# A hybrid decoder layer: attention heads placed between projection blocks, and a split expert product in two passes

### What does this kernel compute?

```python
u = rmsnorm(concat(meta, x), norm1_g)
fq, fk, fv, ff, gq, gk, gv, gr, gz = split(u @ w_in)      # 3x1024, 8, 512, 512, 1024, 1024, 16 columns
# 4 GLA heads (dk 128, dv 256), chunks of 64, b = cumsum(log_sigmoid(gz @ w_gate2 + b_gate) / 16) in a chunk
A = tril((gq * exp(b - b_mid)) @ (gk * exp(b_mid - b)).T)
o = A @ gv + (gq * exp(b)) @ S;  S = exp(b_last) * S + (gk * exp(b_last - b)).T @ gv
o_gla = rmsnorm(o, gla_norm_g) * silu(gr)
# 8 FoX heads (dim 128): causal softmax attention with the bias c_q - c_k, c = cumsum(log_sigmoid(ff + b_f))
o_fox = rmsnorm(softmax(fq @ fk.T * 128**-0.5 + c_q - c_k) @ fv, fox_norm_g)
h = h + concat(o_gla, o_fox) @ w_out
u2 = rmsnorm(h, norm2_g)
# router: best of 4 groups, then the best 2 of its 8 experts; 32 experts, each 2048 -> 512 -> 2048
y = sum_e weight_e * (silu(u2 @ w_gate_e) * (u2 @ w_up_e)) @ w_down_e
out = rmsnorm(h + y, norm_f_g)[meta tokens dropped]
```

### Which lines change?

Two things are done at once.

1. The projection blocks come in the order of the heads: q, k, v of FoX head 0, then of head 1, and so on for eight heads (24 blocks), then the GLA blocks. The loops over blocks are written out. A FoX head's scores, transposes and values follow blocks `FOX_AT[h]` and the two behind it; the GLA heads follow at blocks 36, 38, 40 and 42. The normalised mix is made between blocks as well, the FoX half first, and the output projection takes the FoX half of its rows first. VectorE instead of GpSimd scales the FoX outputs.
2. The split down units are multiplied with one stationary operand of 128 rows (`hs`, hi and lo side by side) in two passes, hi and lo of the weights, instead of three products with 64 rows. The two halves of the result lie in partitions 0 to 63 and 64 to 127 of the PSUM bank: ScalarE copies the upper one to `ylo`, and VectorE adds it to the lower one into `yrow`. Before, ScalarE copied the bank to `yrow`.

```diff
-    GQ, GK, GV, GR = 0, GH, 2 * GH, 2 * GH + GH * VH
-    FQ = GLA_BLOCKS
-    FK, FV = FQ + FH, FQ + 2 * FH
+    FQ, FK, FV = range(3)
+    GQ = 3 * FH
+    GK, GV, GR = GQ + GH, GQ + 2 * GH, GQ + 2 * GH + GH * VH
...
+        FOX_AT = [max(10 + 2 * h, 3 * h + 6) for h in range(FH)]
+        GLA_AT = [36 + 2 * h for h in range(GH)]
...
+            for c in range(U_IN, U_OUT):
+                if c >= 5:
+                    pe.wait_ge(proj_out, c - U_IN - 1)
+                block_unit(c, bank_of(c)[:, 0:L])
...
+                if (h := head_of(c, FOX_AT)) is not None:
+                    fox_scores(h)
+                if (h := head_of(c - 1, FOX_AT)) is not None:
+                    fox_transpose(h)
+                if (h := head_of(c - 2, FOX_AT)) is not None:
+                    fox_values(h)
+                if c in (33, 34):
+                    fox_mix_t(range(4 * (c - 33), 4 * (c - 33) + 4))
+                if (h := head_of(c - 1, GLA_AT)) is not None:
+                    gla_update(h)
+                if (h := head_of(c - 2, GLA_AT)) is not None:
+                    gla_output(h)
+                if (h := head_of(c, GLA_AT)) is not None:
+                    gla_first(h)
+                if c == 47:
+                    gla_mix_t(0)
+                    gla_mix_t(1)
...
-            for s in range(FH + 2):
-                if s < FH:
-                    if s == 0:
-                        pe.wait_ge(st_ready, GH)
-                        pe.wait_ge(o_gout, GH)
-                        pe.wait_ge(v_ready, GH)
-                    fox_scores(s)
-                if 1 <= s <= FH:
-                    fox_transpose(s - 1)
-                if s >= 2:
-                    fox_values(s - 2)
...
-                    o = bank[2 + i][0:SLOTS, :]
-                    pe.matmul(o, hs[:, q, 0:SLOTS], part(hi[g], i % 2, 512), start=(q == 0), stop=False)
-                    pe.matmul(o, hs[:, q, SLOTS:2 * SLOTS], part(hi[g], i % 2, 512), start=False, stop=False)
-                    ins = pe.matmul(o, hs[:, q, 0:SLOTS], part(lo[g], i % 2, 512), start=False, stop=False)
+                    pe.matmul(bank[2 + i][:, :], hs[:, q, :], part(hi[g], i % 2, 512), start=(q == 0), stop=False)
+                    ins = pe.matmul(bank[2 + i][:, :], hs[:, q, :], part(lo[g], i % 2, 512), start=False,
+                                    stop=(q == SPLIT_DOWN - 1))
...
-            def result(n):
-
-                act.wait_ge(native_used, 2 * n + 2)
+            def result_lo(n):
+
+                act.wait_ge(native_used, 2 * n + 1)
                 act.wait_ge(idx_ready, n + 1)
                 for q in range(4):
-                    ins = act.copy(yrow[:, 512 * q:512 * (q + 1)], bank[2 + q][0:SLOTS, :]).then_inc(y_ready, 1)
+                    act.copy(ylo[:, 512 * q:512 * (q + 1)], bank[2 + q][SLOTS:P, :]).then_inc(y_lo_out, 1)
...
+            def result(n):
+
+                dve.wait_ge(native_used, 2 * n + 2)
+                for q in range(4):
+                    dve.wait_ge(y_lo_out, 4 * n + q + 1)
+                    dve.tensor_tensor(yrow[:, 512 * q:512 * (q + 1)], bank[2 + q][0:SLOTS, :],
+                                      ylo[:, 512 * q:512 * (q + 1)], ALU.add).then_inc(y_ready, 1)
...
                     for j in range(8 + SPLIT_DOWN):
                         lo_of(dve, step_unit(j, n))
+                        if j == 1 and later:
+                            result(n - 2)
```

More of the change, by code:

```diff
@@ L146, in hybrid_layer @@
         assert early.at <= keep_resid_end
+        vf = [fox_pv(f"vf{i}", [P, 1 + TT, HD]) for i in range(2)]
+        pt = fox_pv("pt", [P, 3, P])
+        assert fox_pv.at <= early.at
         proj_area = Area(keep.at)
         proj = proj_area("proj", [P, NB, L])
+        fox_mix = Area(keep.at)("fox_mix", [P, FH, 3, L], F32R)
+        gla_mix = Area(keep.at + 4 * GQ * L)("gla_mix", [P, GH * VH, L], F32R)
+        head = Area(keep.at + 4 * GR * L)
+        sel = head("sel", [FH, FH, P])
+        pr = head("pr", [P, TT, L])
+        ptm = head("ptm", [META, TT, P])
+        lowest = head("lowest", [P, P])
+        assert head.at <= proj_area.at and GK + GH == GQ + GH * VH == GV and GH * VH == FH
         temp = Area(proj_area.at)
@@ L156, in hybrid_layer @@
         reset = gt[1][:, 0, :]
-        mtmp_area = Area(proj_area.at)
-        mtmp = [mtmp_area(f"mtmp{i}", [P, SEQ]) for i in range(2)]
+        mtmp_area = Area(proj_area.at + 2 * 4 * GH * L)
+        mtmp = [mtmp_area(f"mtmp{i}", [P, SEQ]) for i in range(4)]
+        assert mtmp_area.at <= proj_area.at + 3 * 4 * GH * L
         xn_area = Area(keep.at)
@@ L165, in hybrid_layer @@
         ul = u_area("ul", [P, KD, L], F32R)
[L166 to L178, removed]
+        gathered = Area(keep.at)
+        xall = gathered("xall", [P, KD, 2 * SEQ + SLOTS])
+        rows_at = gathered.at
+        u2l = gathered("u2l", [P, TT, D], F32R)
+        yk = Area(keep.at)("yk", [P, TT, 2, D])
+        ex = Area(gathered.at)
         g2b = ex("g2b", [P, D])
@@ L216, in hybrid_layer @@
         up_sb = ex2("up_sb", [SLOTS, FE])
[L217 to L221, removed]
+        rows = Area(rows_at)
+        yrow = rows("yrow", [SLOTS, D])
+        ylo = rows("ylo", [SLOTS, D])
+        assert rows.at <= gathered.at
+        gfb = Area(gathered.at)("gfb", [P, D])
         scratch = nc.dram_tensor("expert_rows", [2 * SEQ, D], F32)
@@ L421, in hybrid_layer, with head_of, fox @@
         upd = [bank[5][:, 0:DV], bank[2][:, 0:DV], bank[7][:, 0:DV], bank[2][:, DV:2 * DV]]
-        FOX0 = U_IN + GLA_BLOCKS
-        HEAD0, PER_HEAD = 7, 4
+        MIX_STEPS = FH // 2 + GH * VH
+        FOX_AT = [max(10 + 2 * h, 3 * h + 6) for h in range(FH)]
+        GLA_AT = [36 + 2 * h for h in range(GH)]
+        def head_of(c, heads):
+            return heads.index(c) if c in heads else None
+        def fox(h, b):
+            return 3 * h + b
         def scores(h, t, keys):
@@ L439, in start_of, with out_bank, out_unit, mix_block @@
             b = c - U_IN
[L440 to L450, removed]
+            return META if b < 3 * FH and b % 3 == FQ or GQ <= b < GQ + GH or b >= GR else 0
+        def out_bank(n, t):
+            return bank[2 * ((n + 1) % 2) + t]
+        def out_unit(n, j):
+            return U_OUT + n * (D // 512) + j
+        def mix_block(i):
+            return (i + KD // 2) % KD
+        def mix_hi(k):
+            return gla_mix[:, k, 0:SEQ] if k < GH * VH else fox_mix[:, k - GH * VH, FK, 0:SEQ]
+        def mix_lo(k):
+            return fox_mix[:, k, FQ, 0:SEQ] if k < GH * VH else fox_mix[:, k - GH * VH, FV, 0:SEQ]
         block = ctx.enter_context(nc.Block())
@@ L465, in _ @@
                          win[:, :, Z_COL:Z_COL + RANK]).then_inc(narrow_in, 16)
[L466 to L476, removed]
+            for c in range(U_IN, U_OUT):
+                b = c - U_IN
+                col = b % 3 * FH * HD + b // 3 * P if b < GQ else GLA_COL0 + (b - GQ) * P
+                load_unit(sp, win[:, :, col:col + P], c)
             for n in range(D // 512):
-                for q in range(D // 512):
-                    load_unit(sp, wout[q * 512:(q + 1) * 512, n * 512:(n + 1) * 512]
-                              .rearrange("(k p) n -> p k n", p=P), U_OUT + n * (D // 512) + q)
+                for j in range(D // 512):
+                    row = P * mix_block(4 * j)
+                    load_unit(sp, wout[row:row + 512, n * 512:(n + 1) * 512]
+                              .rearrange("(k p) n -> p k n", p=P), out_unit(n, j))
             def rows_of(w, e, q):
@@ L604, in _ @@
             pool.dma_start(resid[:, :, :], x[0].rearrange("(t p) d -> p t d", p=P)).then_inc(x_again, 16)
[L606 to L613, removed]
+            pool.wait_ge(mixl_ready, MIX_STEPS)
             pool.dma_start(g2b[:, :], norm2_g[0:1, :].broadcast_to([P, D])).then_inc(routers_in, 16)
@@ L680, in _ @@
             root(1, stat2[:, 0:TT + 1], stat[:, 0:TT + 1])
[L681 to L685, removed]
             def fox_gates():
@@ L779, in fox_sq, with fox_mix_hi @@
                 act.wait_ge(sq_f, h + 1)
-            for s in range(FH + 2):
-                if s < FH:
-                    fox_exp(s)
-                    fox_v(s)
-                if 1 <= s <= FH:
-                    fox_pt(s - 1)
-                if s >= 2:
[L788 to L800, removed]
+            def fox_mix_hi(j):
+                act.wait_ge(mix_t, j // 2 + 1)
+                act.activation(fox_mix[:, 2 * j:2 * j + 2, FK, 0:SEQ],
+                               bank[4 + j][:, :].rearrange("p (h l) -> p h l", h=2), ACT.Copy,
+                               scale=fgain[:, 0:1]).then_inc(mixh_ready, 1)
@@ new lines, in gla_mix_hi @@
+            def gla_mix_hi(k):
+                act.wait_ge(mix_f, k + 1)
+                act.copy(mix_hi(k), mtmp[k % 4][:, :]).then_inc(mixh_ready, 1)
+            g, f = TT * GH, TT * (GH + FH)
+            for c in range(3, U_OUT + 4):
+                hi_unit(act, c)
```

(177 more changed lines are left out.)

268 lines of the change are left out of this document (100 added, 168 removed).

### What did one profiled run look like?

One profiled execution on the slowest core, in us unless ns is written; L12 is line 12 of the kernel. 1 busy time (PEld: TensorE's weight loads), 2 busy tenths in 40 slices (PEclk: granted clock), 3 DMA queues, 4 the chain that ended last, 5 costly groups with the idle time before them and its releaser, 6 DMA issues.

```text
span 1643.5 us, 23306 instructions
## 1 busy us (share of the span) xinstructions
PE 1529.0 (93%) x7054; PEld 1044.7 (64%) x7054; DVE 1150.8 (70%) x1401; ACT 1017.7 (62%) x1336; POOL 116.1 (7%) x122
## 2 busy tenths in 40 slices
PE   6999999999799579999999999999999999999982
PEld 4999999976588456555555555555555555555550
DVE  4544574442453768878878878888887887888863
ACT  4433553333343368778877877877887787787761
POOL 3000000000200000001000101100010010000010
PEclk9999999985699689999999999999999999999996
DMA  9866655520164249999999999999999999999964
GB/s 215 212 179 177 163 148 153 154 103 0 52 230 154 77 184 371 405 400 396 409 406 392 407 407 393 409 404 400 397 412 404 394 411 406 400 405 406 396 286 155
DMA packets 172793, 487.80 MB, mean 297 GB/s; under 512 B 14081, under 2 KB 112433, under 8 KB 122305
## 3 DMA queue, kind: packets, MB, share of 16 engines
q1 hardware_dynamic: 169120, 478.52, 77.3%
q0 software_dynamic: 3632, 8.76, 1.9%
HBM read 480.94 MB, written 18.87 MB: 304 GB/s over the span
## 4 chain that ended last, share of the span: by engine, by line
PE 81%; DVE 8%; ACT 6%; issue 3%; DMA 1%; SPq 0%; DVEq 0%; ACTq 0%; POOLq 0%
PE bank L1757 14%; PE bank L1735 13%; PE bank L1736 10%; PE bank L1472 6%; PE bank L1474 6%; PE bank L1473 6%; DVE lo L408 5%; PE bank L1747 4%; PE bank L1748 4%; PE bank L1749 4%; ACT yrow L880 3%; PE bank L1775 2%; ACT hi L402 2%; PE bank L1665 2%; PE bank L1667 2%
## 5 line engine op out<-in xcount | busy, mean ns | idle before, releaser
L408 DVE TENSOR_TENSOR lo<-raw,hi 128x1024 fp32r<-128x1024 f32 x636 | 734.7, 1212 | 54.4 <-ACT hi L402 54.3
L402 ACT CAST hi<-raw 128x1024 fp32r<-128x1024 f32 x636 | 625.7, 1049 | 31.6 <-PE bank L1736 27.6
L1735 PE MATMUL bank<-hi,xs 128*128 128x512 f32 x1024 | 437.4, 427 | 29.7 <-DVE lo L408 26.3
L1736 PE MATMUL bank<-lo,xs 128*128 128x512 f32 x1024 | 406.9, 397 | 0.0
L1735 PEld LDWEIGHTS bank<-hi,xs 128*128 128x128 f32 x1024 | 193.6, 189 | 169.2 <-DVE lo L408 129.3
L367 DVE TENSOR_TENSOR lo<-raw,hi 128x1024 fp32r<-128x1024 f32 x134 | 164.0, 1231 | 177.2 <-ACT hi L359 177.1
L359 ACT CAST hi<-raw 128x1024 fp32r<-128x1024 f32 x134 | 139.1, 1047 | 209.3 <-PE bank L1474 173.3
L1472 PE MATMUL bank<-uh,hi 128*128 128x272 f32 (+1 forms) x784 | 227.9, 291 | 5.7 <-DVE lo L367 2.9
L1757 PE MATMUL bank<-raw,hf 128*64 128x512 f32 x512 | 226.6, 595 | 0.0
L1474 PE MATMUL bank<-uh,lo 128*128 128x272 f32 (+1 forms) x784 | 226.4, 289 | 0.0
L1473 PE MATMUL bank<-ul,hi 128*128 128x272 f32 (+1 forms) x784 | 226.2, 289 | 0.0
(11 more groups left out here) (299 smaller groups left out, 1256.0 us busy)
## 6 DMA issues: line engine op xcount, KB each, us to landing
raw<-in_w_exp_gate_dram SPq DMA_DIRECT2D x128, 1024.0 KB, 8.3
raw<-in_w_exp_up_dram SPq DMA_DIRECT2D x128, 1024.0 KB, 6.9
raw<-in_w_exp_down_dram SPq DMA_DIRECT2D x128, 1024.0 KB, 8.3
raw<-in_w_in_dram SPq DMA_DIRECT2D x48, 1024.0 KB, 6.1
raw<-in_w_out_dram SPq DMA_DIRECT2D x16, 1024.0 KB, 5.2
yk<-expert_rows SPq DMA_DIRECT2D x8, 512.0 KB, 7.9
resid<-in_x_dram SPq DMA_DIRECT2D x1, 2048.0 KB, 9.0
resid<-in_x_dram POOLq DMA_DIRECT2D x1, 2048.0 KB, 7.8
```

The source lines that it names most:

```text
L402: act.copy(hi[(u.h0 + s) % SPLIT][:, :], raw[u.slot][:, s * HALF:(s + 1) * HALF]).then_inc(hi_ready, 1)
L408: dve.tensor_tensor(lo[(u.h0 + s) % SPLIT][:, :], raw[u.slot][:, s * HALF:(s + 1) * HALF], hi[(u.h0 + s) % SPLIT][:, :].bitcast(F32), ALU. ...
L1735: pe.matmul(bank[b][:, :], x, part(hi[g], i % 2, 512), start=(q == 0 and i == 0), stop=False)
L1736: ins = pe.matmul(bank[b][:, :], x, part(lo[g], i % 2, 512), start=False, stop=(q == 3 and i == 3))
```

### What were the times without the change?

| what | before |
|---|---|
| median of 3 runs | 1644.13 us |
| the profiled execution | 1645.18 us, span 1643.5 us |
| mean granted clock of TensorE | 0.951 |
| PE busy | 1529.0 us (93%) |
| DVE busy | 1150.8 us (70%) |
| ACT busy | 1017.7 us (62%) |
| chain that ended last | PE 81%, DVE 8%, ACT 6%, issue 3% |
| DMA, 1000 to 1100 us | share 0.99, 403 GB/s |

### What happened to the run time?

Faster: a run takes 3.4% less time than it did.

The changed kernel takes 1586.95 us (median of 4, 1585.29 to 1591.0) against 1644.17 us: a ratio of 0.9656, 95% interval 0.9637 to 0.9676. That is 57 us less. The prediction was 1599 us with a range of 1580 to 1614.

What follows compares the result with a forecast made beforehand. The prediction took the FoX heads as held by TensorE's 0.50 clock and the experts' split units by VectorE's rate. Gains 35 + 12 + 2 - 4 = 45 us, experts 0: 1644 - 45 = 1599 us, range 1580 to 1614.

Steps and rivals of the forecast that it cites:

- 4.4 us a head between the blocks, 35 us in all: FoX heads moved between projection blocks: same matmuls at full clock take 4.4 us a head, 35 us instead of 70.
- 12 us around the normalisation and 2 us ahead of the heads: Waits around the mix's normalisation, about 425 to 437 us, and before the first head disappear: 12 and 2 us gained.
- 4 us of new waits: Denser GLA heads and the output projection meeting the GLA half of its mix: 4 us lost to new waits.
- nothing from the experts: Experts: split units run at VectorE's rate, additions offset the saving, a step stays near 30.9 us; 0 us, give or take 10.
- DMA left little room: Experts: DMA, 0.99 busy at 403 GB/s, leaves little room for a shorter step in any case.
- The strongest counter-case: Heads' chain stalls TensorE between blocks, additions lengthen each expert step 1.7 us: about 1655 us; slower by over 0.2%: 0.03.

### Why was the prediction right, and where it missed?

**The main cause.** The eight FoX heads stood alone behind the projections on a TensorE at half its clock, with pauses ahead of them and behind them. Between the last projection product and the first output product lay 84.8 us; in the changed kernel 0.1 us, while the projections with the heads in them last 35.7 us longer. That is 49 of the 57 us. The heads' new order alone brought the kernel from 1644.87 to 1594.19 us; the two passes of the down product alone brought it to 1636.91 us.

**What the heads' stage consisted of.** These figures add up the trace of TensorE from the start of each matmul to the next. In the 84.8 us the heads took 69.3 us, with the granted clock at 0.50, the 1.2 GHz level, from 358 us on. The last products of the GLA heads took 2.4 us and the first transposes of the mix 2.3. For 10.7 us TensorE had no matmul: 1.7 ahead of the heads, 2.6 among them, 6.4 around the normalisation of the mix. Between the blocks of the changed kernel, at the 2.4 GHz level, the same products of the heads take 36.8 us. So 32.5 us were the clock. Two runs bear this out. With twelve products whose result nobody uses in the pause of TensorE ahead of the heads, one execution kept the full clock, a head took 4.85 us where it stood instead of 8.78, and that execution took 1619.35 us. With 120 such products among the heads the clock was 1.00, and the kernel took 1642.73 us, no longer than without them.

**The step "4.4 us a head between the blocks, 35 us in all" held, within 2 us.** It was worked out by halving 8.8 us, on the assumption that TensorE keeps the full clock between blocks. The window from 100 to 387 us shows 1.00 and no idle time. The heads take 36.8 us there, 4.6 each. That the projections grew by 35.7 us, so near to 35, is in part chance. They also took in 2.4 us of transposes of the mix and 2.3 us of the last GLA products. They lost 2.9 us in which TensorE had been idle (248.14 of 251.00 us busy before, 287.00 of 287.00 after). And the block products got 3.1 us shorter, mostly because eight more blocks run on 256 columns instead of 272: their products follow each other at 0.119 us instead of 0.125, which makes 2.4 us by estimate.

**The step "12 us around the normalisation and 2 us ahead of the heads" was sized too large.** Of the stretch from 425 to 437 us only 6.4 us were a pause; the rest were the last head's values, transposes, which are still to be done, and the first output products. All pauses of the stage together are 10.7 us.

**The step "4 us of new waits" failed.** They were set down for the denser GLA heads and for the place where the output projection meets the GLA half of its mix. None appeared: TensorE is busy 287.00 of 287.00 us in the projections and 97.00 of 97.00 in the output projection. Each handover between engines has a block of some 6 us to hide in.

**Gains that were not in the sum.** The narrower blocks and the idle time in the old projections are two. The third is the output projection, 3.9 us shorter. Of these, 0.9 us are transposes of the mix that no longer stand in it, and 3.0 us its products. In the kernel before the first of them still ran at 0.50:

```profile
438.00:439.00 1.00, 1.00 (x5) 0.70 (x4) 0.58 (x2) 0.41 (x1) 1.00 (x2) 0.50 0.00 0
439.00:440.00 1.00, 1.00 (x6) 0.86 (x5) 0.58 (x2) 0.07 (x1) 1.00 (x3) 0.87 0.06 16
```

Half of the some 3.3 us from 436.0 to that rise is 1.7 us, an estimate; the rest of the 3.0 is not explained. Against the gains stand 2.5 us between output projection and first expert. In three other kernels with the same code up to there this stretch took 63.4 to 63.5 us, against 62.7 before and 65.2 in the changed kernel's profile, so most of the 2.5 us belongs to that one execution.

The gain ahead of the experts was put at 35 + 14 - 4 = 45 us. The trace gives 32.5 for the clock, 10.7 for the pauses, 2.9 for idle time in the projections, 3.1 for their products and 3.9 for the output projection, less 2.5: 50.6 us, against 50.4 between the profiles. Two terms were some 6 us too large and others missing or too cautious by more, so that the sum came this near by some luck; that the clock was the greatest part is no luck.

**The step "nothing from the experts" held in its mechanism.** TensorE loses eight of 24 split products a step, 1.9 us. But VectorE makes the low part of each half in 1.2 us, slower than four matmuls of TensorE, so only 0.79 us come off the chain (1.0 was forecast). The four additions on VectorE take 2.47 us, not 2.7, and replace a wait of 1.66 us; from start to start they add 0.66 us (1.1 was forecast). With the additions left out, the passes kept and ScalarE's copy back in its old place, a step took 30.81 us instead of 31.46 and the kernel 1567.35 us. These 20 us under the changed kernel are what the additions give back. The term of 0 us was a little too low: 0.79 - 0.66 = 0.13 us a step in the timeline, 4.8 us over 31 steps between the profiles, and 1.9 us behind the last one. The step was taken as 30.9 us long; it is 31.67, which the start times of any once-a-step instruction show.

**The remark that DMA left little room was not borne out as a limit.** DMA engines were busy 0.99 of the time at 403 GB/s before and 404 after. When the changed kernel left out half of every load in the steps, they moved 206 GB/s, and a step still took 31.49 us, as against 31.51. Without the additions they moved 412 GB/s. Which rate would be the limit was not measured.

**The strongest counter-case did not come.** It had TensorE stalled between blocks by the chain through four engines and each step longer by 1.7 us. Neither happened: the waits of the heads' chain fell on ScalarE and VectorE, which had room, and the additions fell into VectorE's own idle time first. The case was also added up wrongly: 1644 + 54 - 43 = 1655 us keeps the 43 us of the front's gain that the case has lost; with 2 of the 45 us left it comes to 1696 us.

### What carries over to other kernels?

A stage of small matmuls that stands alone should be priced twice: by the work at the full clock, and by the granted clock in its window; work moved between dense blocks may cost half of what it took, as here 36.8 us for 69.3. Compare the new total with each of its parts, since a sum can be met by errors that cancel. When one of several products is saved on a busy TensorE, follow the next engine in the chain through one whole step and write down its idle times with their releasers. What can be gained is the part of those that shrinks, and what an instruction newly given to that engine costs is what it takes beyond the idle time that it fills, as here 0.66 us for 2.47 us of additions. A DMA share near 1 is no proof of a limit: half the bytes left the step as long as it was.

### What did the runs show of the hardware?

**More work in the same time.** 120 products of 128x512 added among the heads, in the kernel before, left the time as it was (1642.73 against 1644.85 us): the granted clock in the stage was 1.00 in place of 0.50. Twelve products in one pause ahead of the stage gave 1619 and 1621 us in two executions and 1647 us in two others, of one and the same program; the mean granted clock was 0.972 and 0.971 in the first two, 0.953 in the others. In the kernel before the clock fell after a pause of TensorE of 1.7 us that ended at 355.5 us, and stayed at 0.50 though TensorE then showed no idle time from 361 to 365 us, and none from 380 to 395:

```profile
357.00:358.00 1.00, 1.00 (x4) 0.41 (x4) 0.00 (x0) 0.00 (x0) 0.00 (x0) 0.67 1.06 414
...
361.00:365.00 4.00, 4.00 (x15) 2.80 (x14) 2.05 (x7) 1.25 (x6) 0.00 (x0) 0.50 0.00 0
```

The Trainium skill, "TensorE: Matmul & The Clock Gate", Part 1, puts the two levels at 1.2 and 2.4 GHz and says that the moment of a change varies from run to run. The four times with twelve products agree with that in so far as one program gives two results. Why the whole stage then stays at the one level or at the other is open.

**A scatter instruction that takes seven times as long, at no cost here.** GpSimd issues the scatter of `yrow` by an indirect DMA. Its instruction took 899 ns before and 6702 ns after, in the median, and the rows landed after 13.0 us instead of 7.0. In the changed kernel it starts behind the additions, 0.95 us after VectorE has begun six low parts in a row; in the kernel before it starts 0.10 us ahead of such a string (994.63 against 994.73 us). The timeline of GpSimd before and in the changed kernel:

```profile
994.63 0.90 POOL L640 DMA_INDIRECT expert_rows<-yrow,idx  x1 [22.09 <-ACT yrow L880]
```

```profile
1006.15 6.70 POOL L644 DMA_INDIRECT expert_rows<-yrow,idx  x1 [15.59 <-DVE yrow L1417]
```

It ends at 1012.85 us, and VectorE's six low parts ran from 1005.20 to 1012.08. In the changed kernel GpSimd was busy 59.46 of the 200 us from 1000 to 1200, with the additions left out 13.25. With the two passes and the additions in the kernel before, without the heads' new order, the instruction took 6706 ns in the median. The Trainium skill, "SBUF — State Buffer", section "SBUF: two separate sides", describes a port pair that VectorE with two SBUF inputs and a GpSimd instruction that reads SBUF hold by turns, each shut out while the other has it. The trace agrees in that GpSimd's instruction lasts until VectorE's string of such instructions is over, and in that it is short where it starts ahead of the string; no run here took VectorE's inputs out of SBUF to prove it. It cost nothing here, since GpSimd still waited 15.59 us for the next result.
